# Key stage of a hybrid attention layer: token normalisation on GpSimd in place of VectorE

### What does this kernel compute?

```python
def rms_norm(x, g):
    xf = x.astype(jnp.float32)
    y = xf * lax.rsqrt(jnp.mean(xf * xf, axis=-1, keepdims=True) + EPS)
    return (y * g.astype(jnp.float32)).astype(x.dtype)

h = rms_norm(x, norm1_g[l]) * (1.0 + sc1) + sh1
# in hybrid_mixer:
proj = h @ w_in
u, q, kc, vc, ksl, vsl, kw, vw, g = jnp.split(proj, splits, axis=-1)
k_cmp = rms_norm(compress_blocks(kv4(kc), *cmp_k), kc_gain)
v_cmp = compress_blocks(kv4(vc), *cmp_v)
k_sel = rms_norm(kv4(ksl), ks_gain)
k_win = rms_norm(kv4(kw), kw_gain)
```

### What was edited?

The product that normalises a tile goes from VectorE to GpSimd, with a semaphore of its own (`g_xn` in place of `v_xn`). VectorE still makes the reciprocal, and waits before it until GpSimd has read the statistics of four tiles before. GpSimd makes tiles 0 to 2 ahead of its loop, and tile `s + 3` at the start of its step `s`, ahead of the stores of that step.

```diff
@@ sp: load of the tokens; pe_t: transposes
-                    e.wait_ge(v_xn, s - NX + 1)
+                    e.wait_ge(g_xn, s - NX + 1)
...
-        e.wait_ge(v_xn, s + 1)
+        e.wait_ge(g_xn, s + 1)
@@ dve_x
         e.wait_ge(a_xr, s + 1)
+        if s >= 4:
+            e.wait_ge(g_xn, s - 3)
         e.reciprocal(out=xst[:, s % 4, 2:3], in_=xst[:, s % 4, 1:2]).then_inc(v_xr, 1)
-        e.wait_ge(v_xr, s + 1)
-        e.tensor_scalar(out=xn[s % 3][:], in0=xs[s % NX][:], scalar1=xst[:, s % 4, 2:3], scalar2=None, op0=ALU.mult).then_inc(v_xn, 1)
@@ pool
+    def pool_xn(e, s):
+        e.wait_ge(v_xr, s + 1)
+        e.tensor_scalar(out=xn[s % 3][:], in0=xs[s % NX][:], scalar1=xst[:, s % 4, 2:3], scalar2=None, op0=ALU.mult).then_inc(g_xn, 1)
+
     def pool(e):
...
+        for s in range(3):
+            pool_xn(e, s)
         for s in range(STEPS):
+            if s + 3 < NT:
+                pool_xn(e, s + 3)
             if s % 4 == 1 and 0 <= (s - 5) // 4 < NG:
                 q = (s - 5) // 4
                 n = n_win(q)
```

More of the change, by code:

```diff
@@ L390, in stage_kv @@
     d_w1, d_w2, d_ov = sem("kv_d_w1"), sem("kv_d_w2"), sem("kv_d_ov")
-    a_xs, a_xr, v_xr, v_xn, p_t = sem("kv_a_xs"), sem("kv_a_xr"), sem("kv_v_xr"), sem("kv_v_xn"), sem("kv_p_t")
+    a_xs, a_xr, v_xr, g_xn, p_t = sem("kv_a_xs"), sem("kv_a_xr"), sem("kv_v_xr"), sem("kv_g_xn"), sem("kv_p_t")
     a_e, v_e = sem("kv_a_e"), sem("kv_v_e")
```

### What does the profiler show before the change?

How to read it: one execution, slowest core, us unless ns; L and a number is a source line. 1 busy time by engine, 2 the same in 40 slices (tenths; PEclk the granted TensorE clock), 3 DMA queues, 4 the chain that set the end, 5 groups by cost and what they waited for, 6 DMA issues and landing times. The chain is left out here.

```text
span 3668.3 us, 48739 instructions; the slowest of 8 cores (3632.9 to 3668.3 us)
## 1 busy us (share of the span) xinstructions
PE 2735.8 (75%) x14693; PEld 1188.5 (32%) x14932; DVE 1322.9 (36%) x2783; ACT 1881.9 (51%) x2607; POOL 186.8 (5%) x197
## 2 busy tenths in 40 slices
PE   5687777776565535788888888878888874699999
PEld 1344444443222222233333333333333332333333
DVE  1455555552121112221212123212233444566665
ACT  0566666651121104777777877877777753311111
POOL 0000000000000020000000000000000000121110
PEclk8888888997777756999999999999999997899999
DMA  5644444433212242101011011010000013412112
GB/s 156 156 117 110 108 112 111 112 86 104 78 44 78 75 99 50 34 1 34 1 33 32 1 32 30 1 30 28 28 26 27 25 45 85 134 46 58 39 32 92
DMA packets 149888, 228.21 MB, mean 62 GB/s; under 512 B 71332, under 2 KB 96676, under 8 KB 149318
## 3 DMA queue, kind: packets, MB, share of 16 engines
q1 hardware_dynamic: 136168, 202.70, 19.8%
q0 software_dynamic: 13472, 22.38, 3.1%
HBM read 202.80 MB, written 34.89 MB: 65 GB/s over the span
## 5 line engine op out<-in xcount | busy, mean ns | idle before, releaser
L1458 ACT ACTIVATE PT<-bk 128x1024 bf16<-128x1024 f32 x1168 | 1154.3, 1023 | 417.8 <-PE bk L1336 382.2
L1355 PE MATMUL bk<-PT,Vsel 128*128 128x512 bf16 x2137 | 642.4, 380 | 230.3 <-ACT PT L1458 224.2
L1336 PE MATMUL bk<-MQ,KT 128*128 128x512 bf16 x2117 | 640.7, 381 | 7.3 <-DVE MQ L1541 4.0
L1355 PEld LDWEIGHTS bk<-PT,Vsel 128*128 128x128 bf16 x2176 | 154.2, 97 | 652.7 <-issue 610.1
L1500 DVE TENSOR_SCALAR rsc<-bk 128x1 f32<-128x1 f32 x128 | 20.0, 156 | 871.0 <-PE bk L1385 870.5
L1336 PEld LDWEIGHTS bk<-MQ,KT 128*128 128x128 bf16 x2176 | 204.6, 97 | 225.3 <-issue 10.7
L1732 ACT ACTIVATE rst<-bk 128x512 f32<-128x512 f32 x128 | 76.2, 597 | 380.2 <-PE bk L1685 343.1
L1698 PE MATMUL bk<-W2b,hid 128*128 128x512 bf16 x1003 | 239.9, 377 | 23.3 <-DVE x L1786 14.7
L1685 PE MATMUL bk<-hT,W1b 128*128 128x512 bf16 x1002 | 223.3, 379 | 17.0 <-DVE hT L1758 8.4
L477 PE MATMUL bk<-Wkv,xT 128*128 128x512 bf16 (+1 forms) x984 | 214.1, 365 | 3.2 <-issue 1.3
L1786 DVE TENSOR_TENSOR x<-bk,x 128x512 f32<-128x512 f32 x256 | 176.1, 691 | 81.2 <-PE bk L1698 73.6
(11 more groups left out here) (198 smaller groups left out, 3118.1 us busy)
## 6 DMA issues: line engine op xcount, KB each, us to landing
xs<-xr SPq DMA_DIRECT2D x128, 512.0 KB, 4.5
wst_a<-w_ada SPq DMA_DIRECT2D x8, 2048.0 KB, 9.0
w2st<-w_ff SPq DMA_DIRECT2D x32, 512.0 KB, 4.0
wst<-w_ada SPq DMA_DIRECT2D x4, 2048.0 KB, 17.7
xt_scr<-xT SPq DMA_DIRECT2D x32, 256.0 KB, 5.4
fxT<-xt_scr SPq DMA_DIRECT2D x16, 512.0 KB, 10.3
xo<-xr SPq DMA_DIRECT2D x16, 512.0 KB, 3.4
out<-xo SPq DMA_DIRECT2D x16, 512.0 KB, 2.6
```

Source lines behind the costliest of these rows:

```text
L1336: mm = e.matmul(o, lhsT=lk, rhs=MQ[p][g][:, s_ // 16, :], start=True, stop=(mk is None))
L1355: mm = e.matmul(OB[g], lhsT=lv, rhs=PT[n % 2][:, g * 512:(g + 1) * 512], start=(idx == 0), stop=(idx == nb - 1))
L1458: e.activation(out=PT[n % 2][:], in_=SC[n % 2][:], func=AF.Exp).then_inc(a_e, 1)
```

### What were the times without the change?

| what | us |
|---|---|
| median of three runs | 3658.64 (3652.76 to 3660.95) |
| profiled execution, own time | 3669.44 |
| its span, slowest core (6) | 3668.3 |
| TensorE matmuls busy | 2735.8 (75%) |
| ScalarE busy | 1881.9 (51%) |
| VectorE busy | 1322.9 (36%) |
| GpSimd busy | 186.8 (5%) |

### What was predicted before the run?

No engine was taken as full in the key stage; the normalisation's latency was on the path. About 1.0 us per group over 32 groups added 32 us, giving 3690 us, range 3640 to 3735.

### Did it help?

Change in run time: +2.7%.

The kernel after takes 3760.4 us (median; before in the same comparison 3659.8 us): ratio 1.0273, 95% interval 1.0251 to 1.0296, so about 100 us slower.

A forecast was written before the change was run, and what follows sets the result against it.

The forecast's parts named there:

- Direction: Key stage: the normalisation's latency lies on the path, no engine being full; slower by over 0.2%, chance 0.68.
- The price of the product: GpSimd's time for normalising one tile: estimated at 1.4 us, between 0.9 us (fill) and 2.60 us (two-operand multiply).
- The forecast's own sum: Key stage: about 1.0 us more per group of four tiles, 32 us over 32 groups, giving 3690 us.
- the slow case: GpSimd as slow as its two-operand multiply: a group loses 2.5 us and more, time passes 3730 us; no separate chance.
- The sum per group: Four tiles: first wait 0.65 us later, second 1.55 us later, third wait's 0.64 us idle gone; about 1.0 us left.
- The stores in front of the second tile: GpSimd's second tile stands behind the key scaling wait and two stores, coming at 530.5 us; TensorE some 1.55 us later.
- VectorE's relief: VectorE loses 0.75 us of work per tile, 96.4 us in all, and is ahead by each group's third wait.
- the third wait of the group: TensorE's third wait for a tile: VectorE is ahead by then, so its 0.64 us idle goes.
- The strongest way to the other side: GpSimd needs about 1 us, VectorE's serial chain shortens, half of 79.2 us waits goes: about 3625 us; no separate chance.
- TensorE's work per tile: Key stage: some 4.5 to 5 us of TensorE work per token tile of 5.7 us, so TensorE is not full.
- The added latency over 63 waits: TensorE's waits for the normalised tile: 45 us more latency than VectorE's if all 63 paid it in full.

### Why was the prediction wrong?

The forecast was 3690 us (range 3640 to 3735): it added about 1.0 us to each of the stage's 32 groups of four tiles. Measured were 3760 us.

The main cause: the normalised tile reaches TensorE later, because GpSimd needs 2.84 us for a product that took VectorE 0.75, and because GpSimd begins one tile of every four only behind a wait for VectorE's scaled keys and two stores. TensorE's wait for the tile rose from 79.2 to 188.9 us, and the key stage became 100 us longer. (The two figures are not the same thing: other waits of TensorE shrank by some 52 us, and its work took 40 to 50 us longer at a lower granted clock.) The two parts were taken apart by shortening the product (columns left out) and by moving the stores behind the next product:

| product on GpSimd | stores where the change has them | stores one step later |
|---|---|---|
| 2.84 us (whole tile) | 3760 us | 3756 us |
| 1.56 us (512 columns) | 3722 us | not run |
| 0.74 us (184 columns) | 3701 us | 3639 us |

(before: 3657 to 3660 us.) Either cure alone leaves 3701 us or more, and both together go below before. The parts do not simply add: with the long product, moving the stores only handed the wait to the next tile (its wait went from none to 2.3 us), and with the short one it was worth 62 us. The columns left out do not act behind the stage: with 184 columns its last transposes start at 851.7 us, with the stores moved as well at 795.9, before at 812.6, which is nearly the whole of the differences in time.

- **Direction: right.** The forecast said that the latency of the product, not VectorE's load, lies on the path, since TensorE was already waiting for the tile. Starting the whole 2.84 us product earlier, with the reciprocal one step ahead and the stores moved, brought the time to 3684 us, 71 us below the stores moved alone, at the same GpSimd load. So it is when the tile comes that costs, not how busy GpSimd is.
- **The price of the product: wrong, by a factor of two.** It was put at 1.4 us, between a fill (0.9 us for as many elements) and a two-operand multiply taken as the worst (2.60 us). It took 2.84 us: the product with one scalar per partition is slower than the multiply of two tiles. The three lengths lie on a line of 2.5 ns per column and 0.29 us besides (0.742, 1.564 and 2.842 us for 184, 512 and 1024 columns). The forecast's own sum with 2.84 in place of 1.4 us gives about 3737 us (32 x 1.44 = 46 us more), so this term is the larger part of the miss of 70 us. The forecast had named the slow case, with a time above 3730 us, and then ended its range at 3735; the range was too narrow on that side.
- **The sum per group: too small at any price, by some 25 to 30 us.** With half of each tile the product took 1.56 us, for which the same sum gives about 3696 us; the kernel took 3722. The step that failed was to shift one group's instants, with all else in place. It held two things fixed that moved. One is TensorE's pace: in the kernel after it came out of the two long waits of a group (4.01 and 3.63 us) with 8 transposes in 1.01 us and the next 8 matmuls in 1.91, where 0.61 and 1.04 are the quick times. With 28 added transposes in each of these two waits, in every second group, those times came back, the granted clock of the stage rose from 0.81 to 0.87 (before: 0.88), and the time fell by 17 us. As TensorE was then nearly as quick as before, the clock is not the main cause: 85 us above before remained. The other is the ring of tile, projection, squares, reduce and next reciprocal, in which a late tile makes the next reciprocal late. VectorE's wait for the squares fits it: 298 us in the kernel after, 188 in the kernel with the short product and the stores moved, where VectorE has the same work. (The 108 us of before are no measure, since VectorE then made the products, 96 us, in that time.) What the ring alone costs was not measured.
- **The stores in front of the second tile: right as a mechanism.** In the kernel after, the reciprocal was there at 528.03 us and the product began at 530.44. With a product of VectorE's length that order alone accounts for the step from 3639 to 3701 us.
- **VectorE's relief: small.** The forecast let the third wait of the group go because VectorE would be ahead by then. It did go, but in part by luck: that tile was ready at 536.11 us, and TensorE, held up by the second tile, only came to it at 536.57. The strongest way to the other side was that relief would win the stage back (3625 us). With product and order out of the way the kernel took 3639 us, some 18 us below before. That is the relief with the handover between the engines already paid; the interval of the ratio (0.9905 to 1.0007) just includes no gain.
- **Sharing between the engines: not seen.** VectorE's reduce (365 and 370 ns), its product of the keys (375 and 375) and its long copy out of PSUM (2512 and 2514) took as long before as after, and the 128 products on GpSimd all lie between 2832 and 2857 ns.
- **Slips that change little.** TensorE's work per tile was put at 4.5 to 5 us; its busy time of 541 us for 128 tiles is 4.2 us. The added latency over 63 waits is 41 us, not 45 (63 x 0.65), and half of 79.2 us off would be about 3619 us, not 3625.

The Trainium skill's page "GPSIMD Engine Reference", section "Engine selection", says that GpSimd is about 2 times slower than VectorE for elementwise work on two inputs, and roughly at line rate with one input. This case's trace does not agree on the second, if the product of one tile by a scalar per partition counts as one input: it took 2.84 us, 3.8 times VectorE's 0.75, and longer than the two-input multiply with 2.60. The measurement decides. On the first, no run here has both engines multiply two inputs of one shape.

### What carries over to other kernels?

Before work goes to an idle engine, ask two things of the trace: who waits for the result, and what stands in front of it in the new engine's queue. An engine that is 5% busy can still be late, if it is slower and begins only behind a store that waits for somebody else. Either give the result a start early enough (here the reciprocal one step earlier, with the stores out of the way, won back some 75 of 100 us), or leave it where it is. And measure the very operation on the new engine: a guess between a fill and a multiply was too low by a factor of two, where the multiply alone (2.60 us for 2.84) would have been close.

### What did the runs show of the hardware?

GpSimd's product of fp32 by a scalar per partition, written as bf16, costs 2.5 ns per column plus 0.29 us, more than its product of two tiles (2.60 us for 1024 columns). TensorE's mean granted clock in the stage was 0.88 before and 0.81 after, where it waits 110 us longer for the tile; with 28 added transposes in each of two waits of every eight tiles it was 0.87, and the time 17 us less.
